# The last 128 near-key positions as stationary operand in an eight-core decoder block

## The chip, the cores and the metric

The kernel is one program on 8 cores of one Trainium2 chip. Every core runs the same instructions on its own 128 output positions of a sequence of 1024, and no core waits for another. The metric is device microseconds of the slowest core; lower is better. Engines are named as in the profile: PE (TensorE), with PEld for its weight loads, DVE (VectorE), ACT (ScalarE), POOL (GpSimd) and SP, whose queue issues nearly all loads.

## The reference

A decoder block: three groups of dilated window attention beside gated linear attention, then a gated FFN. What bears on this case is the first group (window 128, dilation 1), of which each core needs keys and values for the last 640 of its 1024 gathered positions:

```
h = rmsnorm(x, norm1_g[layer])
proj = h @ w_in[layer]
aq, ak, av, gq, gk, gv, gr, glr, ga, gb = jnp.split(proj, IN_SPLIT_POINTS, axis=-1)
aq = partial_rope(aq.reshape(B, S, ATTN_HEADS, ATTN_HEAD_DIM), cos, sin)
ak = partial_rope(ak.reshape(B, S, ATTN_HEADS, ATTN_HEAD_DIM), cos, sin)
scores = jnp.einsum('brhnqd,brhnkd->brhnqk', qb, kk).astype(jnp.float32) * (Dh ** -0.5)
```

`partial_rope` rotates the first 32 of a head's 128 features. `ak` for this group is a product of 640 positions by 1024 features with a 1024 by 512 weight (4 heads of 128).

## The kernel before

Every float32 product is made of three fp32r products: high part of the weight by low part of the activations, high by high, low by high. Weights stream in *units* of 512 KB (128 x 1024 values) through SP's queue into a ring of buffers. ACT rounds a unit to its high part (L1091, semaphore `rounded`), DVE subtracts it for the low part (L1422, `split`), PE multiplies and adds 1 to `multiplied`, which lets SP refill the buffer. `LAST[name]` is the last unit of a named weight; `group_done(eng, name)` waits for `multiplied` to reach it.

The order on each engine is the order in which the code issues. Around the change PE runs these steps:

1. `keys("k0", ...)`, the near keys: 4 units, 8 slabs of 128 input features (k = 0 to 7). For each slab and head the *weight* is stationary and the 640 positions move. The result is k transposed: 128 features of a head in the partitions, positions along the free axis, 4 x 640 values in the five PSUM banks 3 to 7 as one flat strip. A matmul cannot cross a bank of 512 values, so `pieces` cuts each head's 640 columns in two: 512+128, 384+256, 256+384, 128+512. That makes 4 heads x 3 products x 2 pieces = 24 matmuls a slab, at L608. Slab k waits for `ht_ready` k+1, the normed input of this slab (ACT `round_all` L1127, DVE `split_all` L1455).
2. Between slabs stand small steps: after slab 1 `turn_last_queries` (4 transposes, L619), after 2 `second_probs` (8 transposes), after 3 `low_rank` (L763, waits for ACT's copy `turned_copied`), after 4 `second_output` (L717), after 6 `spread_rstd` (L628, waits for DVE's `diag_ready`), after 7 `fold_low_rank` (L773).
3. `values("v0", ...)`: 8 slabs of 15 matmuls, each 512 columns wide with the positions stationary (L585 to L587), into the same banks 3 to 7. Each bank waits at the first slab for `k_read`, that is, until DVE has read the keys out of it. Before slab 1 stands `gate_logits(0)` (L798, two matmuls, waits for `glr_ready`), before slab 5 `near_scores` (L808, waits for `k_ready`, the rotated keys, and `z_read`), before slab 7 `turn_near_probs`.

DVE's side is `rotate_keys("k0", ...)`: after `group_done` two reads of the banks (L1466, two heads each, 1280 values a partition, times the row scale `rstd_b`), then `split_low_rank` (L1576, after ACT's `glr_t` copy L1235), then the rotation of 32 partitions by 2560 values in four instructions (L1471, L1473, L1476, L1481), the last of which gives `k_ready`. Then `split_until(LAST["v0"])` and `mask_scores`, which waits for the near scores.

ACT's side: `rstd_b` (L1231) after the spread, `round_gate(0)`, then `glr_t` (L1235) after the fold, then `soft_gate(0)` (L1243, after `gate_logits(0)`), the last unit of v0, `round_gate(1)`, and the exponentials of the near scores.

Further on, PE carries the rest of the block. SP holds its queue twice on the way: until DVE's `b_cum_ready` 8 (L430) and until the unit `gk3` is multiplied (L450); after that it runs against the buffers that PE frees.

Of the kernel before, what the change touches and what calls it, by code (L numbers as in the profile page):

```python
# [22 lines left out]
ALU = mybir.AluOpType  # L23
# [7 lines left out]
P = 128  # L31
# [10 lines left out]
NEAR = S - NEAR0  # L42
NEAR_T = NEAR // P
BAND = 2 * P
BLOCK = P // 4
# [143 lines left out]
def block_program(nc):  # L189
# [25 lines left out]
    with ExitStack() as ctx:  # L215
        base = -(-nc.sbuf_base // 64) * 64

        def sb(name, at_kb, shape, dtype=F32):
            return nc.alloc_sbuf_tensor_at(name, shape, dtype, offset=base + int(at_kb * 1024))

        def sem(name):
            return ctx.enter_context(nc.semaphore(name))
# [14 lines left out]
        rope0 = sb("rope0", 148, [ROPE, 2, NEAR])  # L237
        mask0 = sb("mask0", 153, [P, BAND])
        at_hi = sb("at_hi", 128, [P, HEADS, KC, P], F32R)
        at_lo = sb("at_lo", 144, [P, HEADS, KC, P], F32R)  # L240
# [110 lines left out]
        def banks(b, n):  # L351
            return ps[:, b:b + n, :].rearrange("p b n -> p (b n)")
# [20 lines left out]
        q_copied, q_roped, q_turned, q_ready = sem("q_copied"), sem("q_roped"), sem("q_turned"), sem("q_ready")  # L373
        k_read, k_ready, v_ready = sem("k_read"), sem("k_ready"), sem("v_ready")
        scores_done, scores_masked = sem("scores_done"), sem("scores_masked")
        neg_ready, probs_ready = sem("neg_ready"), sem("probs_ready")
# [3 lines left out]
            sem(n) for n in ("below_ready", "lift_ready", "attn_ready", "attn_turned", "attn_rounded", "attn_split"))  # L380
        glr_weighted, glr_done, glr_copied, glr_scaled, glr_folded, glr_hi_ready, glr_ready = (
            sem(n) for n in ("glr_weighted", "glr_done", "glr_copied", "glr_scaled", "glr_folded", "glr_hi_ready",
                             "glr_ready"))
# [20 lines left out]
            sem(n) for n in ("x3_ready", "squared_f", "summed_f", "root_f", "rstdf_ready", "x3g_ready", "out_stored"))  # L404
        down_done, squared_l = sem("down_done"), sem("squared_l")
        out_ready = [sem(f"out_ready{n}") for n in range(2)]
# [142 lines left out]
        def _(pe):  # L549
# [226 lines left out]
            def spread_rstd():  # L776
# [7 lines left out]
            pe.wait_ge(v_ready, 4)  # L784
            keys("k0", 4, HEADS, NEAR, 3,
                 lambda k, first, width: ht_hi[:, k, NEAR0 + first:NEAR0 + first + width],
                 lambda k, first, width: ht_lo[:, k, NEAR0 + first:NEAR0 + first + width],
                 features_ready=ht_ready, after={1: turn_last_queries, 2: second_probs, 3: low_rank, 4: second_output, 6: spread_rstd,
                        7: fold_low_rank})
            pe.wait_ge(o_copied, 2)  # L790
# [22 lines left out]
            def turn_near_probs():  # L813
# [257 lines left out]
        def _(act):  # L1071
# [333 lines left out]
        def _(dve):  # L1405
# [54 lines left out]
            def rotate_keys(name, first_bank, n, kt, width, per_token, rope, rot, after_sin=None, after_cos=None,  # L1460
                            after_read=None, read_by=(slice(0, HEADS),)):

                group_done(dve, name)
                src = banks(first_bank, HEADS * width // HALF).rearrange("p (h n) -> p h n", h=HEADS)
                for heads in read_by:
                    dve.tensor_tensor(kt[:, heads, :], src[:, heads, :], over(per_token, heads.stop - heads.start, width),  # L1466
                                      ALU.mult).then_inc(k_read, 1)
                if after_read is not None:
# [103 lines left out]
            def split_low_rank():  # L1572

                dve.wait_ge(glr_hi_ready, 1)
# [11 lines left out]
            dve.wait_ge(rows_done, 1)  # L1586
            rotate_keys("k0", 3, 4, k0, NEAR, rstd_b[:, NEAR0:S], rope0, rot0, after_read=split_low_rank,
                        read_by=(slice(0, 2), slice(2, HEADS)))

# [274 lines left out]
            for n in range(2):  # L1864
# [6 lines left out]
            dve.wait_ge(x3_ready, 3)  # L1871
            dve.tensor_tensor_reduce(square[:, last], x2[:, last], x2[:, last], 1.0, 0.0, ALU.mult, ALU.add,
                                     ssf[:, 2:3]).then_inc(squared_l, 1)
            dve.wait_ge(squared_l, 1)
            dve.wait_ge(squared_f, 2)
# [126 lines left out]
```

## Time and profile before

| | |
|---|---|
| time, median of 3 runs | 435.32 us (434.66 to 461.05) |
| the profiled execution's own time | 435.47 us |
| its span (core 3, the slowest) | 433.7 us |
| spans of the eight cores | 430.6 to 433.7 us |
| mean granted TensorE clock of the cores | 0.996 to 0.999 |
| near keys on PE | about 86.6 to 126.9 us |
| v0 on PE | 128.9 to 159.8 us |

The span lies 1.8 us inside the profiled execution's time. A row of the timeline gives start, duration, engine, line, operation, tiles and shapes; the bracket behind it is the engine's idle time before the row and what ended it. Matmul durations are modelled and overlap, so the pace of PE is read from the distance between starts and not from durations.

### The profile page before, as it was taken

Reading aid. Unit: us, or ns where it says so; the run is one execution under the profiler, and the core shown is the slowest. Engines: PE = TensorE matmul, PEld = TensorE weight load, DVE = VectorE, ACT = ScalarE, POOL = GpSimd, SP = SyncE. Lnnn points to the kernel's source line nnn. Section 1 sums busy time; section 2 is a strip of 40 time slices with the busy share of each in tenths; the row PEclk is TensorE's granted clock in tenths of the full one; section 3 lists DMA queues with packets and bytes.
Section 4 is the critical chain, followed back from the end, with each engine's and each line's share of the span. In section 5 each row is a group of like instructions: output and inputs, shape, how many; then the busy total and the mean of one; then the engine's idle time right before and its main releaser. Section 6 shows DMA issues by size and latency. Waiting matters only on the chain.

```text
span 433.7 us, 5969 instructions; the slowest of 8 cores (430.6 to 433.7 us)
## 1 busy us (share of the span) xinstructions
PE 420.5 (97%) x2242; PEld 351.5 (81%) x2242; DVE 333.6 (77%) x455; ACT 285.3 (66%) x400; POOL 24.3 (6%) x40
## 2 busy tenths in 40 slices
PE   8999999999999999989999999999999999999994
PEld 6978988886978777878888898888887788888873
DVE  2668879765469596797958678865999999998884
ACT  4766678658824186366758657657767977886683
POOL 1520000000200000100300002000000000000001
PEclk9999999999999999999999999999999999999998
DMA  7999999997732100104929999999999999999931
GB/s 188 257 347 312 337 317 319 269 324 192 204 84 65 50 7 2 30 2 117 292 60 336 314 304 319 333 333 318 311 323 332 335 317 333 326 331 331 317 142 49
DMA packets 29085, 102.77 MB, mean 237 GB/s; under 512 B 3584, under 2 KB 3712, under 8 KB 29056
## 3 DMA queue, kind: packets, MB, share of 16 engines
q1 hardware_dynamic: 27216, 96.62, 70.4%
q10 hardware_dynamic: 1152, 4.19, 3.3%
q0 software_dynamic: 688, 1.58, 1.3%
q8 instruction: 18, 0.29, 0.3%
q14 instruction: 11, 0.09, 0.1%
HBM read 101.85 MB, written 0.52 MB: 236 GB/s over the span
## 4 chain that ended last, share of the span: by engine, by line
PE 70%; DMA 14%; DVE 6%; ACT 5%; issue 2%; SPq 1%; ACTq 0%; DVEq 0%
PE ps L608 14%; DMA raw<-wstream 14%; PE ps L944 8%; PE ps L562 7%; PE ps L564 7%; PE ps L563 7%; PE ps L585 4%; DVE wbuf L1422 4%; PE ps L587 4%; PE ps L586 4%; PE ps L957 2%; ACT wbuf L1091 2%; PE ps L619 2%; PE ps L1052 2%; PE ps L1054 1%
## 5 line engine op out<-in xcount | busy, mean ns | idle before, releaser
L1422 DVE TENSOR_TENSOR wbuf<-raw,wbuf 128x1024 fp32r<-128x1024 f32 x170 | 201.7, 1230 | 37.5 <-ACT wbuf L1091 36.5
L1091 ACT ACTIVATE wbuf<-raw 128x1024 fp32r<-128x1024 f32 x170 | 171.5, 1056 | 37.9 <-DMA raw<-wstream 27.3
L562 PE MATMUL ps<-wbuf,h_hi 128*128 128x512 f32 x168 | 66.6, 396 | 0.5 <-DVE h_lo L1790 0.4
L564 PE MATMUL ps<-wbuf,h_lo 128*128 128x512 f32 x168 | 65.5, 390 | 0.0
L563 PE MATMUL ps<-wbuf,h_hi 128*128 128x512 f32 x168 | 65.5, 390 | 0.0
L608 PE MATMUL ps<-ht_hi,wbuf 128*128 128x512 f32 (+3 forms) x256 | 60.0, 356 | 0.0
L608 PEld LDWEIGHTS ps<-ht_hi,wbuf 128*128 128x128 f32 x256 | 44.3, 188 | 6.7
L562 PEld LDWEIGHTS ps<-wbuf,h_hi 128*128 128x128 f32 x168 | 31.6, 188 | 8.2 <-DVE h_lo L1790 1.3
L608 PE MATMUL ps<-ht_lo,wbuf 128*128 128x512 f32 (+3 forms) x128 | 37.1, 371 | 0.4 <-DVE ht_lo L1455 0.4
L564 PEld LDWEIGHTS ps<-wbuf,h_lo 128*128 128x128 f32 x168 | 31.5, 188 | 6.7
L563 PEld LDWEIGHTS ps<-wbuf,h_hi 128*128 128x128 f32 x168 | 31.6, 188 | 6.1
L944 PE MATMUL ps<-at_hi,wbuf 128*128 128x512 f32 (+3 forms) x128 | 34.0, 356 | 0.0
L944 PEld LDWEIGHTS ps<-at_hi,wbuf 128*128 128x128 f32 x128 | 22.8, 189 | 3.4
L608 PEld LDWEIGHTS ps<-ht_lo,wbuf 128*128 128x128 f32 x128 | 21.7, 189 | 4.4 <-issue 1.5
L944 PE MATMUL ps<-at_lo,wbuf 128*128 128x512 f32 (+1 forms) x64 | 22.4, 351 | 0.0
L1052 PE MATMUL ps<-wbuf,hid_hi 128*128 128x512 f32 x40 | 16.6, 416 | 0.0
L1152 ACT ACTIVATE p<-p,stats 128x256 f32<-128x256 f32 x12 | 6.0, 501 | 15.8 <-DVE stats L1492 15.8
L585 PE MATMUL ps<-wbuf,ht_hi 128*128 128x512 f32 x40 | 15.9, 396 | 0.1
L1054 PE MATMUL ps<-wbuf,hid_lo 128*128 128x512 f32 x40 | 15.7, 393 | 0.0
L1053 PE MATMUL ps<-wbuf,hid_hi 128*128 128x512 f32 x40 | 15.6, 390 | 0.0
L586 PE MATMUL ps<-wbuf,ht_hi 128*128 128x512 f32 x40 | 15.6, 390 | 0.0
L587 PE MATMUL ps<-wbuf,ht_lo 128*128 128x512 f32 x40 | 15.6, 390 | 0.0
(261 smaller groups left out, 682.2 us busy)
## 6 DMA issues: line engine op xcount, KB each, us to landing
raw<-wstream SPq DMA_DIRECT2D x162, 512.0 KB, 13.7
xt_raw<-xt SPq DMA_DIRECT2D x8, 512.0 KB, 15.9
x_all<-xtok ACTq DMA_DIRECT2D x8, 512.0 KB, 6.5
raw<-xblk SPq DMA_DIRECT2D x8, 512.0 KB, 12.6
x_raw<-x3t SPq DMA_DIRECT2D x4, 256.0 KB, 8.1
x<-xtok SPq DMA_DIRECT2D x1, 512.0 KB, 8.9
gain_sb<-gain SPq DMA_DIRECT2D x1, 512.0 KB, 11.1
gainf_sb<-gainf SPq DMA_DIRECT2D x1, 512.0 KB, 13.2
```

The costliest lines, as they stand in the source:

```text
L562: pe.matmul(dst, x_hi[:, k, :], w_lo[:, kk, :], start=first, stop=False)
L563: pe.matmul(dst, x_hi[:, k, :], w_hi[:, kk, :], start=False, stop=False)
L564: mm = pe.matmul(dst, x_lo[:, k, :], w_hi[:, kk, :], start=False, stop=last)
L585: pe.matmul(bank(b), x_hi(k, t), w_lo[:, kk, :], start=(k == 0), stop=False)
L586: pe.matmul(bank(b), x_hi(k, t), w_hi[:, kk, :], start=False, stop=False)
L587: mm = pe.matmul(bank(b), x_lo(k, t), w_hi[:, kk, :], start=False, stop=(k == KC - 1))
L608: mm = pe.matmul(flat[:, at:at + m], a[:, kk, cols], x(k, at - h * width, m), start=at // HALF not in opened, stop=(k == KC - 1 and a is w ...
L944: mm = pe.matmul(dst[:, :, q:P], a[:, t, :], s[:, :, t, q:P], start=(t == 0 and s is at_lo), stop=(t == KC - 1 and a is x_lo), skip_group_ ...
L1052: pe.matmul(bank(4 + half), x_hi, w_lo[:, kk, :], start=first, stop=False)
L1054: mm = pe.matmul(bank(4 + half), x_lo, w_hi[:, kk, :], start=False, stop=last)
L1091: act.activation(rounded_or_low[WHI[u]][:, :], raw[RAW[u]][:, :], ACT.Copy).then_inc(rounded, 1)
L1422: dve.tensor_tensor(rounded_or_low[RAW[u]][:, :], raw[RAW[u]][:, :], rounded_or_low[WHI[u]][:, :].bitcast(F32), ALU.subtract).then_inc(spl ...
```

## The change

The near keys get a loop of their own, `near_keys`. The first 512 positions are done as before, weight stationary, but each head now has one whole PSUM bank (3 to 6), so that a product is one matmul of 512 columns. The last 128 positions (`TAIL0` on) are the *stationary* operand, and the weight's 512 columns (all four heads) move into bank 7: 3 matmuls. A slab thus has 15 matmuls of 512 columns. The tail in bank 7 comes out with positions in the partitions, so it has to be turned: ACT copies it to `k_tail` with the row scale (semaphore `tail_copied` 1), PE transposes its four heads into bank 2 behind `gate_logits(0)` (`tail_turned`), and ACT copies bank 2 into the last 128 columns of `k0` (`tail_copied` 2). DVE reads 1024 values twice in place of 1280, and waits for `tail_copied` 2 between `split_low_rank` and the rotation. v0 now waits at its banks for `k_read` 3, 3, 4, 4 and, at bank 7, `tail_copied` 1.

```diff
+            def near_keys(after):
+                for j in range(4):
...
+                        for h in range(HEADS):
+                            cols = slice(h * HD, (h + 1) * HD)
+                            for a, x in ((w_hi, ht_lo), (w_hi, ht_hi), (w_lo, ht_hi)):
+                                pe.matmul(bank(3 + h), a[:, kk, cols], x[:, k, NEAR0:TAIL0],
+                                          start=(k == 0 and x is ht_lo), stop=(k == KC - 1 and a is w_lo))
+                        for x, a in ((ht_lo, w_hi), (ht_hi, w_hi), (ht_hi, w_lo)):
+                            mm = pe.matmul(bank(7), x[:, k, TAIL0:S], a[:, kk, :], start=(k == 0 and x is ht_lo),
+                                           stop=(k == KC - 1 and a is w_lo))
...
+            def logits_and_tail():
+                gate_logits(0)
+                pe.wait_ge(rstd_ready_b, 1)
+                pe.wait_ge(tail_copied, 1)
+                turn([k_tail[:, h * HD:(h + 1) * HD] for h in range(HEADS)], turn_in(2), tail_turned)
...
-            values("v0", [(3 + t, k_read, 3 if t < 2 else 4) for t in range(NEAR_T)],
+            values("v0", [(3, k_read, 3), (4, k_read, 3), (5, k_read, 4), (6, k_read, 4), (7, tail_copied, 1)],
...
-                   {1: lambda: gate_logits(0), 5: near_scores, 7: turn_near_probs})
+                   {1: logits_and_tail, 5: near_scores, 7: turn_near_probs})
...
+            group_done(act, "k0")
+            act.activation(k_tail[:, :], bank(7), ACT.Copy, scale=rstd_tok[:, KC - 1:KC]).then_inc(tail_copied, 1)
             act.wait_ge(glr_folded, 1)
-            act.activation(glr_t[:, :], banks(0, 2), ACT.Copy).then_inc(glr_hi_ready, 1)
+            act.activation(glr_t[:, :], banks(0, 2), ACT.Copy).then_inc(glr_copied, 1)
+            act.wait_ge(tail_turned, 1)
+            act.activation(k0[:, :, HALF:NEAR], bank(2).rearrange("p (h n) -> p h n", h=HEADS), ACT.Copy)\
+                .then_inc(tail_copied, 1)
...
+            def low_rank_and_tail():
+                split_low_rank()
+                dve.wait_ge(tail_copied, 2)
+
+            rotate_keys("k0", 3, 4, k0, NEAR, rstd_b[:, NEAR0:TAIL0], rope0, rot0, after_read=low_rank_and_tail,
+                        read_by=(slice(0, 2), slice(2, HEADS)), read_width=HALF)
```

Two semaphores are given up for the two new ones (`glr_hi_ready` and `squared_l`); their waits stand on counters that were there already.

The end of the near keys on PE, from the last head of slab 7 to the first matmul of v0. Before:

```order
L608 MATMUL ps<-ht_lo,wbuf_94 128x128
L608 MATMUL ps<-ht_lo,wbuf_94 128x512
L608 MATMUL ps<-ht_hi,wbuf_94 128x128
L608 MATMUL ps<-ht_hi,wbuf_94 128x512
L608 MATMUL ps<-ht_hi,wbuf_113 128x128
L608 MATMUL ps<-ht_hi,wbuf_113 128x512
L773 MATMUL ps<-glr_full,fold 128x512 [waits glr_scaled,o_copied]
L773 MATMUL ps<-glr_full,fold 128x512
L585 MATMUL ps<-wbuf_114,ht_hi 128x512 [waits k_read,split,o_copied]
```

and in the changed kernel:

```order
L800 MATMUL ps<-ht_lo,wbuf_94 128x512
L800 MATMUL ps<-ht_hi,wbuf_94 128x512
L800 MATMUL ps<-ht_hi,wbuf_113 128x512
L803 MATMUL ps<-wbuf_94,ht_lo 128x512
L803 MATMUL ps<-wbuf_94,ht_hi 128x512
L803 MATMUL ps<-wbuf_113,ht_hi 128x512
L776 MATMUL ps<-glr_full,fold 128x512 [waits glr_scaled,o_copied]
L776 MATMUL ps<-glr_full,fold 128x512
L588 MATMUL ps<-wbuf_114,ht_hi 128x512 [waits k_read,split,o_copied]
```

The first operand behind the arrow moves, the second is stationary. The 128-column pieces are gone, and three matmuls of 512 moving weight columns close the slab.

PE from the last bank of v0's slab 0 to slab 1. Before:

```order
L585 MATMUL ps<-wbuf_114,ht_hi 128x512 [waits k_read]
L586 MATMUL ps<-wbuf_95,ht_hi 128x512
L587 MATMUL ps<-wbuf_95,ht_lo 128x512
L798 MATMUL ps<-glr_t,gate_parts 128x512 [waits glr_ready,gate_split]
L798 MATMUL ps<-glr_t,gate_parts 128x512
L585 MATMUL ps<-wbuf_114,ht_hi 128x512
```

and in the changed kernel:

```order
L588 MATMUL ps<-wbuf_114,ht_hi 128x512 [waits tail_copied]
L589 MATMUL ps<-wbuf_95,ht_hi 128x512
L590 MATMUL ps<-wbuf_95,ht_lo 128x512
L820 MATMUL ps<-glr_t,gate_parts 128x512 [waits glr_ready,gate_split]
L820 MATMUL ps<-glr_t,gate_parts 128x512
L622 MATMUL ps<-ident,k_tail 128x128 [waits tail_copied,rstd_ready_b]
L622 MATMUL ps<-ident,k_tail 128x128 x3
L588 MATMUL ps<-wbuf_114,ht_hi 128x512
```

Four transposes are added behind the logits, and the bank's wait is on ACT's copy.

ACT over the same stretch. Before:

```order
L1231 ACTIVATE rstd_b<-ps 128x1024 [waits rows_done]
L1226 ACTIVATE gate_parts<-gate_raw 128x128 [waits gate_loaded]
L1235 ACTIVATE glr_t<-ps 128x1024 [waits glr_folded]
L1243 ACT_TABLE_LOAD [waits z_done]
L1243 ACTIVATE soft<-ps,vecs 128x1024 [waits neg_bias_ready]
L1091 ACTIVATE wbuf_93<-raw_60 128x1024 [waits loaded3,multiplied]
```

and in the changed kernel:

```order
L1260 ACTIVATE rstd_b<-ps 128x1024 [waits rows_done]
L1255 ACTIVATE gate_parts<-gate_raw 128x128 [waits gate_loaded]
L1264 ACTIVATE k_tail<-ps,stats 128x512 [waits multiplied]
L1266 ACTIVATE glr_t<-ps 128x1024 [waits glr_folded]
L1268 ACTIVATE k_134<-ps 128x4x128 [waits tail_turned]
L1277 ACT_TABLE_LOAD [waits z_done]
L1277 ACTIVATE soft<-ps,vecs 128x1024 [waits neg_bias_ready]
L1120 ACTIVATE wbuf_93<-raw_60 128x1024 [waits loaded3,multiplied]
```

One copy is added ahead of `glr_t` and one behind it; the second stands ahead of the soft gate.

## Rows read from the trace of the kernel before

**Rows 1.** The page: busy time and share of the span, then the chain by engine.

```profile
PE 420.5 (97%) x2242; PEld 351.5 (81%) x2242; DVE 333.6 (77%) x455; ACT 285.3 (66%) x400; POOL 24.3 (6%) x40
...
PE 70%; DMA 14%; DVE 6%; ACT 5%; issue 2%; SPq 1%; ACTq 0%; DVEq 0%
```

**Rows 2.** Stretches of PE: us, busy (x), granted clock, DMA share, GB/s.

```profile
113.60:117.53 3.93, 3.93 (x27) 1.00 0.65 200
117.53:121.35 3.82, 3.82 (x25) 1.00 0.60 167
...
132.80:146.50 13.70, 13.70 (x61) 1.00 0.26 73
```

**Rows 3.** Timeline: PE at the end of slab 6 of the near keys.

```profile
117.56 0.46 PE L608 MATMUL ps<-ht_lo,wbuf 128*128 128x512 f32 x2
...
118.54 0.51 PE L608 MATMUL ps<-ht_lo,wbuf 128*128 128x384 f32 x2
...
121.38 0.59 PE L628 MATMUL ps<-diag,ones 128*128 128x512 f32 x1
```

**Rows 4.** Timeline: slabs 1 to 3 of the near keys, ACT and PE.

```profile
91.25 0.57 PE L608 MATMUL ps<-ht_lo,wbuf 128*128 128x512 f32 x2 [0.42 <-DVE ht_lo L1455]
...
95.18 0.60 PE L619 MATMUL ps<-ident,q_tok 128*128 128x128 f32 x4
...
95.82 0.60 ACT L1139 ACTIVATE q_t<-ps 128x512 f32<-128x512 f32 x1 [0.91 <-PE ps L619]
...
103.39 1.00 ACT L1214 ACTIVATE pt<-ps 128x1024 f32<-128x1024 f32 x1
...
104.44 3.64 PE L763 MATMUL ps<-xt_raw,glr_w 128*32 128x512 f32 x32
```

**Rows 5.** Timeline: what `diag_ready` and the fold wait for, ACT and DVE.

```profile
116.51 1.06 ACT L1117 ACTIVATE x_all<-x_all 128x1024 f32<-128x1024 f32 x1 [0.71 <-DMA x_all<-xtok]
...
117.57 0.58 ACT L1219 ACTIVATE o<-ps 128x512 f32<-128x512 f32 x1
...
118.61 1.22 DVE L1552 TENSOR_TENSOR diag<-ident,stats 128x1024 f32<-128x1024 f32 x1
...
123.30 1.03 ACT L1231 ACTIVATE rstd_b<-ps 128x1024 f32<-128x1024 f32 x1 [4.00 <-PE ps L628]
...
124.36 1.22 DVE L1581 TENSOR_TENSOR glr_full<-glr_full,rstd_b 128x1024 f32<-128x1024 f32 x1 [2.62 <-ACT rstd_b L1231]
```

**Rows 6.** Timeline: from the end of the near keys to the soft gate.

```profile
127.21 2.89 DVE L1466 TENSOR_TENSOR k<-ps,rstd_b 128x1280 f32<-128x1280 f32 x2 [1.00 <-PE ps L608]
...
128.85 0.47 PE L585 MATMUL ps<-wbuf,ht_hi 128*128 128x512 f32 x1
...
130.13 1.23 DVE L1576 TENSOR_TENSOR glr_t<-ps,glr_t 64x1024 fp32r<-64x1024 f32 x1
...
133.07 1.28 ACT L1243 ACT_TABLE_LOAD   x1 [3.21 <-PE ps L798]
```

**Rows 7.** Timeline: the rotation on DVE, and the scores that wait for it.

```profile
131.40 3.19 DVE L1471 STREAM_SHUFFLE rot<-k 32x2560 f32<-32x2560 f32 x1
...
140.21 2.81 DVE L1481 TENSOR_TENSOR k<-k,rot 32x2560 f32<-32x2560 f32 x1
...
146.51 1.72 PE L808 MATMUL ps<-k,q_t 128*32 128x256 f32 x28
...
148.52 0.42 DVE L1488 CUSTOM_DVE_ANT_0 p<-ps,mask 128x256 f32<-128x256 f32 x1 [4.36 <-PE ps L808]
```

**Rows 8.** The chain of work in order of time: start, us, what.

```profile
95.34 0.45 PE ps L619 x4
...
398.48 20.02 DMA raw<-wstream
```

**Rows 9.** What SP's queue waited for: us in total, times, longest.

```profile
SPq L450 <- PE ps L608: 17.6, 1, 17.6
```

**Rows 10.** All engines by stretch: PE, PEld, DVE, ACT, POOL busy; clock, DMA share, GB/s.

```profile
220.00:225.00 5.00, 5.00 (x24) 4.14 (x23) 2.62 (x3) 2.31 (x3) 0.00 (x0) 1.00 0.04 9
...
240.00:250.00 10.00, 9.94 (x48) 8.36 (x48) 6.14 (x7) 5.91 (x7) 0.00 (x0) 1.00 1.00 318
```

More of the change, by code:

```diff
@@ L43 @@
 NEAR_T = NEAR // P
+TAIL0 = S - P
 BAND = 2 * P
@@ L238, in block_program @@
         mask0 = sb("mask0", 153, [P, BAND])
+        k_tail = sb("k_tail", 176, [P, HEADS * HD])
         at_hi = sb("at_hi", 128, [P, HEADS, KC, P], F32R)
@@ L380, in block_program @@
             sem(n) for n in ("below_ready", "lift_ready", "attn_ready", "attn_turned", "attn_rounded", "attn_split"))
-        glr_weighted, glr_done, glr_copied, glr_scaled, glr_folded, glr_hi_ready, glr_ready = (
-            sem(n) for n in ("glr_weighted", "glr_done", "glr_copied", "glr_scaled", "glr_folded", "glr_hi_ready",
+        glr_weighted, glr_done, glr_copied, glr_scaled, glr_folded, glr_ready = (
+            sem(n) for n in ("glr_weighted", "glr_done", "glr_copied", "glr_scaled", "glr_folded",
                              "glr_ready"))
@@ L784, in _ @@
             pe.wait_ge(v_ready, 4)
[L785 to L789, printed above, removed]
+            def near_keys(after):
+                for j in range(4):
+                    n = FIRST["k0"] + j
+                    unit_ready(n)
+                    w_hi, w_lo = halves(n, 2)
+                    for kk in range(2):
+                        k = 2 * j + kk
+                        pe.wait_ge(ht_ready, k + 1)
+                        for h in range(HEADS):
[6 more added lines that the diff above has]
+                                           stop=(k == KC - 1 and a is w_lo))
+                        if kk == 1:
+                            mm.then_inc(multiplied, 1)
+                        if k in after:
+                            after[k]()
+            near_keys({1: turn_last_queries, 2: second_probs, 3: low_rank, 4: second_output, 6: spread_rstd,
+                       7: fold_low_rank})
             pe.wait_ge(o_copied, 2)
@@ L1460, in rotate_keys @@
             def rotate_keys(name, first_bank, n, kt, width, per_token, rope, rot, after_sin=None, after_cos=None,
-                            after_read=None, read_by=(slice(0, HEADS),)):
+                            after_read=None, read_by=(slice(0, HEADS),), read_width=SUB):
                 group_done(dve, name)
-                src = banks(first_bank, HEADS * width // HALF).rearrange("p (h n) -> p h n", h=HEADS)
+                src = banks(first_bank, HEADS * read_width // HALF).rearrange("p (h n) -> p h n", h=HEADS)
                 for heads in read_by:
-                    dve.tensor_tensor(kt[:, heads, :], src[:, heads, :], over(per_token, heads.stop - heads.start, width),
-                                      ALU.mult).then_inc(k_read, 1)
+                    dve.tensor_tensor(kt[:, heads, 0:read_width], src[:, heads, :],
+                                      over(per_token, heads.stop - heads.start, read_width), ALU.mult).then_inc(k_read, 1)
                 if after_read is not None:
@@ L1572, in split_low_rank @@
             def split_low_rank():
-                dve.wait_ge(glr_hi_ready, 1)
+                dve.wait_ge(glr_copied, 2)
                 low = slice(P // 2, P)
@@ L1871, in _ @@
             dve.wait_ge(x3_ready, 3)
-            dve.tensor_tensor_reduce(square[:, last], x2[:, last], x2[:, last], 1.0, 0.0, ALU.mult, ALU.add,
-                                     ssf[:, 2:3]).then_inc(squared_l, 1)
-            dve.wait_ge(squared_l, 1)
+            link(dve.tensor_tensor_reduce(square[:, last], x2[:, last], x2[:, last], 1.0, 0.0, ALU.mult, ALU.add,
+                                          ssf[:, 2:3]))
+            follow()
             dve.wait_ge(squared_f, 2)
```

5 lines of the change are left out of this document (2 added, 3 removed).

## The prediction

> **What bounds the kernel now.** I read the page first. PE is busy 97% of the span and carries 70% of the chain that ended last; transfers carry 14% of it [rows 1]. So time taken out of PE's stream can shorten the kernel, wherever PE does not wait for somebody else afterwards. Next the stretches of PE's own: one slab of the near keys takes 3.93 and 3.82 us (slabs 5 and 6), at a granted clock of 1.00, while four slabs of v0, 60 matmuls of 512 columns, take 13.70 us [rows 2]. Then the timeline, for every place where PE waits while it does the near keys, and for what hangs on their end. There are three such places ahead of v0. Slab 1 starts at 91.25 after an idle 0.42 us, on DVE's `ht_lo`. The low-rank product starts at 104.44, at the moment at which ACT's copy of the turned probabilities (103.39, 1.00 us) is done [rows 4]. And the spread at 121.38 [rows 3] needs `diag`, which is done at 118.61 + 1.22 = 119.83 [rows 5]: today 1.5 us early. Last the chain in order of time and SP's waits, for the second half.
>
> **What is removed.** A slab has 24 matmuls and 24 weight loads for 4 x 3 x 640 = 7680 columns; afterwards 15 of 512, which are 7680 columns too. The saving is all in what a matmul costs beside its columns. The first head of slab 6 takes 118.54 - 117.56 = 0.98 us for three pairs of 512 and 128 columns [rows 3]; three of 640 columns at v0's pace would be less: v0 has 13.70 / 60 = 0.228 us for 512 columns [rows 2]. Fifteen at that pace are 3.42 us. The mean slab is (3.93 + 3.82) / 2 = 3.88, so a slab saves 0.46 us, eight of them 3.7 us. That the tail has the positions stationary and the weight moving changes nothing, since v0 has the same form. Here I weigh a rule. The rows say that a pair of 512 and 128 columns costs 0.33 us, 0.10 more than one of 512 [rows 2, 3], and that the same columns in more pieces cost more. The Trainium skill, TensorE: Matmul & The Clock Gate, section Back-to-back issue gap, has N/2.4 + 2.5 ns between warm matmuls, by which nine matmuls fewer save 0.02 us a slab and 0.2 us in all, against 3.7 us by the rows. The trace does not agree with that formula at this pace; the rows decide the sum, and the formula's result stands below as a rival.
>
> **What of it stays.** I go along PE.
> - Slab 0: ends sooner, and PE waits for the same `ht_lo`; slab 1 starts at 91.25 as before [rows 4]. Saved 0.
> - Slab 1: 0.46. The four turns behind it (95.18), and with them ACT's `q_t` (95.82, idle 0.91 us on these turns), move up by it, and ACT runs on from there without a gap as long as any up to 103.39 [rows 4]. So the low-rank product starts 0.46 earlier. Slabs 2 and 3 finish 0.92 us sooner still, but PE spends that waiting for ACT. Saved so far 0.46.
> - Slabs 4, 5, 6: 1.38 more, 1.84 in all. PE would reach the spread at 119.54. `diag` is ready at 119.83 less what ACT's squares move up. They can move up 0.46, unless the last row tile holds them: it was already waited for 0.71 us at 116.51 [rows 5]. Between 0 and 0.3 us are lost here; I take 0.15.
> - Slab 7: 0.46. The fold behind it needs `glr_scaled`, which comes 1.03 + 1.22 and some 0.05 us of hand-over after the spread (123.30, 124.36) [rows 5]; the new slab lasts 3.42. Covered.
>
> So the fold and v0 begin 1.84 - 0.15 + 0.46 = 2.15 us earlier. v0's first bank waits for DVE's first read, which today takes 2.89 / 2 us from 127.21 and ends just ahead of 128.85 [rows 6]; with 1024 values instead of 1280 it gets shorter. Bank 7 waits for ACT's new copy: 128 x 512 out of PSUM takes 0.58 us at L1219 [rows 5], and ACT is idle until the fold is done. Both cost nothing; without that cover, each would delay v0 by its own length.
>
> **What is added.** On PE four transposes, 0.45 us by the chain's row for the same four [rows 8]. Net 2.15 - 0.45 = 1.70 us, if the rotated keys are in time. The wait added on DVE is the sharp one. Behind DVE's wait for the turned tail stand the rotation, the split of v0's last unit and the near mask. Before, the rotation began at 131.40, 2.55 us after v0's first matmul at 128.85, and was over at 140.21 + 2.81 = 143.02 [rows 6, 7], 14.17 us after v0's start. PE came to the near scores at 146.51, 17.66 us after it [rows 7]. Afterwards: ACT saw the logits at 133.07, 4.22 us after v0's start [rows 6]; four turns 0.45, the second copy 0.6 (like `q_t`, 0.60) [rows 4], a hand-over of 0.1. The rotation starts 5.4 us after v0's start, 2.85 later than before, and is over at 17.0. PE comes at 17.66 + 0.45 = 18.1. About 1.1 us of the 3.5 us cushion are left, so the wait is hidden by v0's slabs 1 to 4. The price without that cover is 1 us for 1 us. What is late next: the soft gate, 1.05 us later on ACT against v0's start, but it begins at 133.07 [rows 6] and is first asked for at the near scores, 13 us on; and DVE's split of v0's last unit (about 1.2 us, like L1576 [rows 6]), done 18.2 us after v0's start, for slab 6, which comes behind the scores and slab 5, some 5 us after PE's 18.1. `glr_t` is not delayed: ACT's first copy lies inside the fold.
>
> **Does it reach the end?** From the near scores to about 222 us PE, DVE and ACT hand work to each other (the mask waited 4.36 us for PE's scores [rows 7]), so all of them move up together. The transfers are then restarted by PE: SP sat 17.6 us on L450 until PE had done `gk3` [rows 9], the core moved 9 GB/s at 220 to 225 us and 318 at 240 to 250 [rows 10]. From there the queue is full until the last unit, issued at 398.48, lands 20.02 us later [rows 8]. The full stretch starts earlier by what PE is earlier, so its end should be too.
>
> The sum against the profiled execution's own time: 435.47 - 1.70 = 433.77. That execution lies 0.15 above the median of the runs, 435.32, so against the median 433.6 us.
>
> **The rivals.**
> - *Only columns count* (the formula of the rule, as a mechanism of this kernel: weight loads and extra pieces are hidden behind the 7680 columns). Slabs would keep 3.88 us, and 0.45 us of turns would be added: 435.8. Against it stand 0.98 us for the first head and 0.228 for 512 columns [rows 2, 3]; for it, that busy times of PE are modelled. Chance 0.08.
> - *Given back downstream*: the full stretch of transfers does not start earlier, or other waits between 160 and 222 us do not move, and PE's lead is spent waiting. For it: transfers have 14% of the chain [rows 1] and the end hangs on one [rows 8]. Against it: PE releases them. About 435.3, no change. Chance 0.17.
> - *More than the sum*: the slabs at 0.55 saved each, and diag in time. Five slabs count: 2.75 - 0.45 = 2.3, so 433.0; should part of slabs 2 and 3 be kept as well, up to 3.2 us, 432.1. Chance 0.15.
> - *Slower*: the turned tail comes late. The place is the near scores, which wait for `k_ready`; the first 1.1 us of lateness are free, the next 1.7 us eat the gain, so from 2.8 us on it decides. It would take a tail path of 8.2 us from v0's start instead of 5.4, for instance if ACT is held between its two copies. 4 us late would give 436.5. Chance 0.05.
> - My forecast, 433.1 to 434.4: chance 0.55.
>
> **How the numbers follow.** The likeliest gives 433.6. From 432.3 to 436.0 the range holds the forecast, the no-gain cases and most of the larger gain; the bound of the unknown copy, half or twice 0.6 us, is inside the cushion. Two per cent, 8.7 us, is about what a measurement of this kernel can tell from no change. No case comes near it on the fast side (0.01), and only a stall that none of the rows shows would on the slow side (0.03), so within 2% has 0.96.
>
> **What would show it.** In the changed kernel: a slab of the near keys at 3.4 us (if 3.8, only columns count); the low-rank product near 104.0 and a wait ahead of it; the spread near 119.7; v0's first matmul near 126.7; the rotation starting 5.4 us after that; the near scores near 144.8 with no idle time ahead of them; L450's release 1.7 us earlier than before; the last unit landing near 416.8. If the scores wait for `k_ready`, or the last unit lands at 418.5 all the same, the step on cover or the one on transfers is wrong.

## The result, and the profile after

The changed kernel takes 433.83 us (median of 17 runs; the kernel before, on the same chip, 435.5 over 17 runs). The ratio is 0.9959, with a 95% interval of 0.9942 to 0.9976: 1.8 us less, between 1.0 and 2.5. The forecast was 433.6, 1.7 us less. Two later comparisons of the same two kernels on another chip gave 0.9944 (0.9932 to 0.9956) and 0.9957 (0.9936 to 0.9978). Some executions of every kernel ran at a lower granted clock on part of the cores (450 us and more), and all ratios and averages leave these out.

The time is that of the slowest core, and it scatters by a microsecond or two. Where a difference is smaller than that, I also give the span averaged over all cores and executions. On the later chip it was 431.34 and 431.47 us before and 429.05 and 429.28 after: 2.2 to 2.3 us less.

The page of the profiled execution is of its slowest core, core 0, at 433.5 us; the execution itself took 435.35. This core is not typical: the other seven span 429.2 to 431.3, and the medians of the two groups of four cores went from 431.9 and 431.5 to 430.2 and 430.0. What held core 0 comes further down. First the page, busy times and the chain by engine:

```profile
PE 419.0 (97%) x2174; PEld 347.8 (80%) x2174; DVE 335.7 (77%) x455; ACT 283.4 (65%) x402; POOL 24.1 (6%) x40
...
PE 78%; DVE 8%; DMA 6%; ACT 5%; issue 1%; SPq 1%; ACTq 0%; POOL 0%; DVEq 0%
```

PE is as full as before [rows 1], with 68 matmul records fewer (2242 to 2174; 72 pieces fewer and 4 transposes more are in the program). Now the near keys and what follows, from the timeline of core 0 (start, duration, engine, line, operation, shapes; in brackets the idle time and what ended it):

```profile
91.19 0.50 PE L800 MATMUL ps<-ht_lo,wbuf 128*128 128x512 f32 x1 [0.96 <-DVE ht_lo L1489]
...
94.72 0.60 PE L622 MATMUL ps<-ident,q_tok 128*128 128x128 f32 x4
...
95.36 0.60 ACT L1168 ACTIVATE q_t<-ps 128x512 f32<-128x512 f32 x1 [0.54 <-PE ps L622]
...
102.92 1.00 ACT L1243 ACTIVATE pt<-ps 128x1024 f32<-128x1024 f32 x1
...
103.98 2.35 PE L766 MATMUL ps<-xt_raw,glr_w 128*32 128x512 f32 x20 [0.93 <-ACT pt L1243]
```

Slab 1 starts where it did (91.25 in [rows 4]), after a longer wait. The four turns start 0.46 us earlier than in [rows 4], and with them ACT and the low-rank product, ahead of which PE now waits 0.93 us. Next, the stretches of slab 5 and slab 6 (PE, PEld, DVE, ACT and POOL busy; clock, DMA share, GB/s), for [rows 2]:

```profile
112.82:116.32 3.50, 3.50 (x18) 2.91 (x17) 1.45 (x2) 3.49 (x9) 2.24 (x4) 1.00 0.77 225
116.32:119.72 3.40, 3.40 (x16) 2.82 (x15) 2.55 (x7) 1.66 (x4) 0.00 (x0) 1.00 0.64 174
```

A slab takes 3.50 and 3.40 us instead of 3.93 and 3.82. The rest of the way to the near scores, again from the timeline of core 0, for [rows 3, 5 to 7]:

```profile
117.30 1.22 DVE L1586 TENSOR_TENSOR diag<-ident,stats 128x1024 f32<-128x1024 f32 x1
...
119.72 1.88 PE L631 MATMUL ps<-diag,ones 128*128 128x512 f32 x4
...
124.89 1.88 PE L776 MATMUL ps<-glr_full,fold 128*128 128x512 f32 x4
125.09 0.69 ACT L1264 ACTIVATE k_tail<-ps,stats 128x512 f32<-128x512 f32 x1 [2.23 <-PE ps L803]
125.19 2.36 DVE L1500 TENSOR_TENSOR k<-ps,rstd_b 128x1024 f32<-128x1024 f32 x2 [0.64 <-PE ps L803]
...
130.53 0.60 PE L622 MATMUL ps<-ident,k_tail 128*128 128x128 f32 x4
131.16 0.60 ACT L1268 ACTIVATE k<-ps 128x512 f32<-128x512 f32 x1 [3.33 <-PE ps L622]
...
131.83 3.13 DVE L1505 STREAM_SHUFFLE rot<-k 32x2560 f32<-32x2560 f32 x1
...
140.57 2.81 DVE L1515 TENSOR_TENSOR k<-k,rot 32x2560 f32<-32x2560 f32 x1
...
144.71 1.93 PE L830 MATMUL ps<-k,q_t 128*32 128x256 f32 x32
```

`diag` is done at 118.52, 1.2 us ahead of the spread. The rotation is over at 143.38 and PE comes to the scores at 144.71 without an idle time: a cushion of 1.33 us is left. From the low-rank product on, the starts of these steps relative to each other are the same in every core of these two profiles to a few hundredths, so they show more than the whole time does. As distances, all from the timelines (before: core 3, after: core 0):

| stretch on PE | before | after | gained |
|---|---|---|---|
| slab 1 to low-rank product | 13.19 | 12.79 | 0.40 |
| low-rank product to spread | 16.94 | 15.74 | 1.20 |
| spread to v0's first matmul | 7.47 | 6.84 | 0.63 |
| v0's first matmul (126.56) to near scores | 17.66 | 18.15 | -0.49 |
| sum | | | 1.74 |

The table starts at slab 1, where both of these cores wait for DVE's `ht_lo`. Most cores do not. Before, cores 4 to 7 go from slab 0 into slab 1 without a wait and take 7.82 us from the first matmul of the near keys to the four turns (8.11 to 8.51 in cores 0 to 3); afterwards cores 2, 3, 4, 6 and 7 take 7.00 to 7.04 (7.70 to 8.26 in the other three). Core 4 before:

```profile
86.25 0.64 PE L608 MATMUL ps<-ht_lo,wbuf 128*128 128x512 f32 x2
...
94.07 0.60 PE L619 MATMUL ps<-ident,q_tok 128*128 128x128 f32 x4
```

and core 2 in the changed kernel:

```profile
86.71 0.58 PE L800 MATMUL ps<-ht_lo,wbuf 128*128 128x512 f32 x1
...
93.75 0.60 PE L622 MATMUL ps<-ident,q_tok 128*128 128x128 f32 x4
```

In such a core slab 0 saves its 0.4 us too: 0.8 us up to the turns, and 2.1 us with the last three rows of the table. From the turns to the low-rank product every core takes 9.25 or 9.26 us, before and after: this is where the savings of slabs 2 and 3 are lost.

From the scores on nothing changed where nothing disturbed a core: 34.8 to 35.4 us to ACT's `attn_hi`, 40.8 more to the load behind `gk3` (L450, now L453), and 209.5 to 210.1 more to the end of the core's span, before and after alike; the exception before is core 3 with 211.3, and after core 0 in the first two. Over this last stretch, up to 425 us, PE has the same three idle times in every core of both profiles, 0.18, 0.22 or 0.23 and 0.36 to 0.42 us, each for DVE. Core 3 before has one more:

```profile
421.35 0.44 PE L619 MATMUL ps<-ident,hidden 128*128 128x128 f32 x2 [0.80 <-DVE hidden L1853]
```

### The profile page after: what moved, and what is told of

The parts are those of the page before. It is cut to its first block, busy times and chain, and to the rows that moved or that the text cites. A ratio compares the mean times of both kernels' runs of the same rounds, so it can differ in the third digit from the quotient of the medians.

```text
span 433.5 us, 5837 instructions; the slowest of 8 cores (429.2 to 433.5 us)
## 1 busy us (share of the span) xinstructions
PE 419.0 (97%) x2174; PEld 347.8 (80%) x2174; DVE 335.7 (77%) x455; ACT 283.4 (65%) x402; POOL 24.1 (6%) x40
## 4 chain that ended last, share of the span: by engine, by line
PE 78%; DVE 8%; DMA 6%; ACT 5%; issue 1%; SPq 1%; ACTq 0%; POOL 0%; DVEq 0%
PE ps L611 10%; PE ps L565 9%; PE ps L567 9%; PE ps L566 9%; PE ps L973 8%; DMA raw<-wstream 5%; DVE wbuf L1456 4%; PE ps L588 4%; PE ps L590 4%; PE ps L589 4%; PE ps L800 3%; PE ps L986 2%; PE ps L1083 2%; PE ps L1081 2%; PE ps L1082 2%; PE ps L622 2%
## 5 line engine op out<-in xcount | busy, mean ns | idle before, releaser
L1120 ACT ACTIVATE wbuf<-raw 128x1024 fp32r<-128x1024 f32 x170 | 168.7, 1053 | 21.7 <-DMA raw<-wstream 11.7
L611 PE MATMUL ps<-ht_hi,wbuf 128*128 128x512 f32 x128 | 35.0, 396 | 0.0
L611 PEld LDWEIGHTS ps<-ht_hi,wbuf 128*128 128x128 f32 x128 | 24.6, 192 | 5.5
L611 PE MATMUL ps<-ht_lo,wbuf 128*128 128x512 f32 x64 | 21.2, 413 | 0.0
L800 PE MATMUL ps<-ht_hi,wbuf 128*128 128x512 f32 x64 | 19.8, 391 | 0.0
L1361 ACT ACTIVATE ah_hi<-ps,vecs 128x512 fp32r<-128x512 f32 x8 | 5.5, 686 | 16.1 <-PE ps L973 16.1
L588 PE MATMUL ps<-wbuf,ht_hi 128*128 128x512 f32 x40 | 16.0, 399 | 0.0
L1414 ACT ACTIVATE silu_g<-ps,stats 128x256 f32<-128x256 f32 x11 | 5.2, 472 | 16.4 <-PE ps L567 16.4
L1083 PE MATMUL ps<-wbuf,hid_lo 128*128 128x512 f32 x40 | 15.7, 392 | 0.0
```

Source lines behind the costliest of these rows:

```text
L588: pe.matmul(bank(b), x_hi(k, t), w_lo[:, kk, :], start=(k == 0), stop=False)
L611: mm = pe.matmul(flat[:, at:at + m], a[:, kk, cols], x(k, at - h * width, m), start=at // HALF not in opened, stop=(k == KC - 1 and a is w ...
L800: pe.matmul(bank(3 + h), a[:, kk, cols], x[:, k, NEAR0:TAIL0], start=(k == 0 and x is ht_lo), stop=(k == KC - 1 and a is w_lo))
L1083: mm = pe.matmul(bank(4 + half), x_lo, w_hi[:, kk, :], start=False, stop=last)
L1120: act.activation(rounded_or_low[WHI[u]][:, :], raw[RAW[u]][:, :], ACT.Copy).then_inc(rounded, 1)
```

## The experiments

Each kernel is the changed one with one edit, all_three with three. Ratios are to the kernel before on the same chip. The distances on PE that the table above uses are given for each as medians of the eight cores; in the changed kernel these are 15.74 (low-rank product to spread), 6.83 and 18.13.

**What a piece costs (cut_all).** Heads 0 to 2 of every slab get two matmuls again:

```diff
-                                pe.matmul(bank(3 + h), a[:, kk, cols], x[:, k, NEAR0:TAIL0],
-                                          start=(k == 0 and x is ht_lo), stop=(k == KC - 1 and a is w_lo))
+                                for at, m in (((0, 384), (384, 128)) if h < 3 and k in range(KC) else ((0, HALF),)):
+                                    pe.matmul(bank(3 + h)[:, at:at + m], a[:, kk, cols],
+                                              x[:, k, NEAR0 + at:NEAR0 + at + m],
+                                              start=(k == 0 and x is ht_lo and at == 0),
...
```

> The changed kernel with heads 0 to 2 of each slab of the near keys cut again into a piece of 384 and one of 128 columns (9 of 15 matmuls), so 24 matmuls a slab for the same 7680 columns; the tail stays turned. Theory (a piece costs time of its own): a slab lasts 3.8 to 3.9 us, the near scores come 2.1 to 2.4 us later than in the changed kernel, and the time is about 436.0, half a microsecond above the kernel before (the four transposes). Rival, only columns count: a slab stays at 3.4 us and the time at 433.8.

Measured: 435.14 us, ratio 1.0029 (1.0017 to 1.0041), 1.3 us *above* the kernel before. The three slabs between low-rank product and spread take 17.38 us, 1.64 more than uncut: 0.55 a slab, 61 ns for each of the 9 added matmuls, more than the 0.40 that a slab of the kernel before had over the new one. That kernel has as many matmuls a slab, but six pieces of 128 columns where this one has nine, so the half microsecond above the kernel before that I expected was too little. Slab 6 in the timeline of its core 2, where a row of x4 is two pairs (117.44 to 118.01):

```profile
117.44 0.74 PE L801 MATMUL ps<-ht_hi,wbuf 128*128 128x384 f32 x4
118.01 0.45 PE L801 MATMUL ps<-ht_lo,wbuf 128*128 128x384 f32 x2
...
119.73 0.45 PE L801 MATMUL ps<-ht_lo,wbuf 128*128 128x512 f32 x1
120.02 0.63 PE L801 MATMUL ps<-ht_hi,wbuf 128*128 128x512 f32 x2
120.49 0.39 PE L806 MATMUL ps<-wbuf,ht_lo 128*128 128x512 f32 x1
```

A pair of 384 and 128 columns takes 0.285 us, one matmul of 512 in the uncut part 0.23. The columns are the same, so the rival "only columns count" falls.

**Which piece costs (cut_half).** The same edit with `((0, 256), (256, 256))`.

> The changed kernel with heads 0 to 2 of each slab cut into two pieces of 256 columns instead of 384 and 128; 24 matmuls a slab. With 384 and 128 the three slabs from the low-rank product to the spread took 1.64 us more than uncut, 61 ns for each extra matmul. Theory A (every extra matmul costs the same): again 1.6 us, 17.4 from low-rank product to spread. Theory B (only a 128-column piece costs, since it streams for less time than a weight load takes): 0.3 to 0.5 us, about 16.1.

Measured, one profile: 16.08 us from low-rank product to spread, 0.34 above uncut, 13 ns for each added matmul. Slab 6 in the timeline of its core 2:

```profile
116.89 0.64 PE L801 MATMUL ps<-ht_hi,wbuf 128*128 128x256 f32 x4
117.36 0.40 PE L801 MATMUL ps<-ht_lo,wbuf 128*128 128x256 f32 x2
117.61 0.64 PE L801 MATMUL ps<-ht_hi,wbuf 128*128 128x256 f32 x4
118.08 0.40 PE L801 MATMUL ps<-ht_lo,wbuf 128*128 128x512 f32 x1
```

Two of 256 take 0.24 us, only 0.01 more than one of 512. So it is mainly the 128-column piece that costs, not the number of matmuls; theory B. A third reading, that unequal pieces cost, can be read off the kernel before, whose heads 1 and 2 are cut into 384 and 256. Head 1 starts at 118.54 [rows 3]; head 3 in the same timeline:

```profile
120.36 0.50 PE L608 MATMUL ps<-ht_lo,wbuf 128*128 128x128 f32 x2
```

Six pairs in 1.82 us are 0.303 us for 640 columns, where v0's pace would give 0.285: 0.02 for an unequal cut without a narrow piece. By the same reckoning the pair of 512 and 128 (0.327) costs 0.04, and the pair of 384 and 128 above 0.06.
**Which slabs count (cut_023).** The cut of cut_all with `k in (0, 2, 3)`.

> The same cut, in slabs 0, 2 and 3 alone. Theory (the savings of these three slabs are spent waiting for the low part of slab 1's input and for ScalarE's copy ahead of the low-rank product): PE's idle time ahead of the low-rank product shrinks from 0.93 us to about 0.1, that ahead of slab 1 from 0.96 to 0.5, the near scores start where they do in the changed kernel (within 0.2 us), and the time stays at 433.8 (within 0.4). Rival (all eight slabs count alike): scores 1.3 us later, time 435.1.

Measured: 432.72 us, ratio 0.9965 (0.9951 to 0.9978), the changed kernel's within the intervals. It is 0.0064 (2.8 us) below cut_all from the same chip and the same runs of before, and 2.74 us by the averaged span (429.70 against 432.44): the other five slabs at 0.55 make 2.75. PE has no idle time ahead of the low-rank product any more:

```profile
103.10 3.21 PE L766 MATMUL ps<-xt_raw,glr_w 128*32 128x512 f32 x28
```

From the turns to it the cores take 9.34 or 9.35 us instead of 9.25. So of 1.1 us added in slabs 2 and 3 all but 0.1 vanishes in the wait for ACT, as the prediction had it. Slab 0 is another matter. Its first matmul, slab 1 and the turns in the timeline of core 0:

```profile
86.17 0.58 PE L801 MATMUL ps<-ht_lo,wbuf 128*128 128x384 f32 x2
...
90.33 0.40 PE L801 MATMUL ps<-ht_lo,wbuf 128*128 128x512 f32 x1
...
93.75 0.60 PE L622 MATMUL ps<-ident,q_tok 128*128 128x128 f32 x4
```

Seven cores of eight take 7.58 us here, against 7.00 to 7.04 in the undisturbed cores of the changed kernel, and do not wait ahead of slab 1; only core 3 does (0.43 us). So in most cores the pieces of slab 0 are paid in full, and the theory missed this. The averaged spans say the same, though from two chips. cut_023 gains 1.60 us on the kernel before, the changed kernel 2.2 to 2.3, and cut_all loses 1.14, which is 3.3 to 3.4 above the changed kernel or six slabs at 0.55.

**The cushion ahead of the scores (late_5).** ACT delays the copy that completes the keys:

```diff
+            for _ in range(5):
+                link(act.activation(k_tail[:, :], bank(2), ACT.Copy))
+                follow()
             act.activation(k0[:, :, HALF:NEAR], bank(2).rearrange("p (h n) -> p h n", h=HEADS), ACT.Copy)\
```

> The changed kernel with five idle copies of bank 2 into k_tail on ScalarE, one behind the other, ahead of the copy that completes the keys; 3.3 to 3.8 us. Theory (the cushion ahead of the near scores is 1.3 us): the near scores wait for the rotated keys and start 2.1 to 2.5 us later than in the changed kernel, the time rises by as much, to 436.0 to 436.3. Rival (the cushion is larger, or the lead is given back downstream anyway): time within 0.4 of 433.8.

Measured: 434.66 us, ratio 1.0015 (1.0006 to 1.0024). The copies made the rotation 3.15 us late (8.40 us behind v0's first matmul instead of 5.25), a little less than expected; the scores start 20.14 after v0 instead of 18.13. In the timeline of core 0, the end of the rotation and the scores:

```profile
141.66 2.81 DVE L1518 TENSOR_TENSOR k<-k,rot 32x2560 f32<-32x2560 f32 x1
```

```profile
144.62 2.00 PE L830 MATMUL ps<-k,q_t 128*32 128x256 f32 x21 [1.97 <-DVE k L1518]
```

3.15 us of lateness, 2.0 us of delay: 1.1 to 1.2 us are free and the rest is paid one for one at the scores. It reaches the end as well: the averaged span is that of the kernel before on the same chip (431.34 and 431.30), where the changed kernel lies 2.2 to 2.3 us below it on another. This is the rival "slower" in its place, and at 3.1 us of lateness it has just decided; the prediction had put that point at 2.8.

**The price of the turns (no_turn, no_turn_2).** The four transposes are left out, and ACT copies `k_tail` into the keys as it is, so the last 128 keys are left in the wrong layout:

```diff
-                pe.wait_ge(rstd_ready_b, 1)
-                pe.wait_ge(tail_copied, 1)
-                turn([k_tail[:, h * HD:(h + 1) * HD] for h in range(HEADS)], turn_in(2), tail_turned)
...
-            act.wait_ge(tail_turned, 1)
-            act.activation(k0[:, :, HALF:NEAR], bank(2).rearrange("p (h n) -> p h n", h=HEADS), ACT.Copy)\
+            act.wait_ge(z_done, 1)
+            act.wait_ge(tail_copied, 1)
+            act.activation(k0[:, :, HALF:NEAR], k_tail[:, :].rearrange("p (h n) -> p h n", h=HEADS), ACT.Copy)\
```

> The changed kernel without the four transposes of the tail: ScalarE copies the tail into the keys as it is, so the last 128 keys are wrong in layout; all other work is done. Theory (the four transposes are the price of the new form, and the end follows PE): scores 0.45 us earlier against v0's start, time 433.8 - 0.45 = 433.35. Rival (the end hangs on the transfers and does not follow so small a lead): 433.8.

Measured: 430.68 us, ratio 0.9927 (0.9913 to 0.9942). Against the first ratio of the changed kernel that is 1.4 us, three times the expected 0.45, while v0 to scores is 17.64, only 0.49 shorter. The two ratios come from different chips, so I ran both again side by side.

> The changed kernel, a third time, as the yardstick for the run without turns beside it. Ratio to the kernel before between 0.994 and 0.996.

> The changed kernel without the four transposes of the tail (the last 128 keys stay in the wrong layout), against the yardstick on the same chip. Its first ratio was 0.9927, which lay 1.4 us under the changed kernel's first ratio from another chip, where its stretch from v0 to the near scores was only 0.50 us shorter. Theory (the transposes cost 0.5 us, the rest was the chip and the spread of the early stage): 0.5 us below the yardstick, within 0.5. Rival (they cost more than their own time somewhere): 1.2 us or more below it.

Measured: again_2 432.0 us, ratio 0.9957 (0.9936 to 0.9978); no_turn_2 431.31 us, ratio 0.9937 (0.9915 to 0.9958): 0.7 us by the medians, 0.9 by the ratios. v0 to scores is again 0.50 shorter. The intervals overlap, so the time of the slowest core does not settle whether it is 0.5 or 1.0; the distance does for the place itself, and no other stretch differs. The averaged span gives 0.67 us (428.61 against 429.28), with a scatter of 0.1 to 0.2, and against the kernel before the version without turns gains 2.87 us on the one chip and 2.86 on the other. So the 1.4 us came from comparing slowest cores of two chips, and the turns cost 0.5 to 0.7.

**Getting back what slabs 2 and 3 lost (again, early_pt).** The changed kernel once more as yardstick, and ACT's copy of the probabilities ahead of the second row of squares:

```diff
-                square_row(t)
-                round_all(3 + t)
                 if t == 1:
                     act.wait_ge(probs_turned, 2)
                     act.activation(pt12[:, :], banks(1, 2), ACT.Copy).then_inc(turned_copied, 1)
+                square_row(t)
+                round_all(3 + t)
```

> The changed kernel as it is, once more, as the yardstick of this chip for the runs beside it. Ratio to the kernel before 0.996 (0.9942 to 0.9976 the first time). By core: 15.7 us from the low-rank product to the spread, 6.84 from there to v0, 18.1 to the near scores, and 250.6 to 251 from the scores' hand-over to the end of the span less 35.

> The changed kernel with ScalarE's copy of the turned probabilities moved ahead of the second row of squares. Theory (slabs 2 and 3 of the near keys have 0.93 us of saving that is spent waiting for this copy): PE's idle time ahead of the low-rank product goes, and the near scores come 0.4 to 0.9 us earlier, less where the spread begins to wait for the diagonal (0.4 to 1.2 us of room): time 0.4 to 0.9 below the changed kernel. Rival (the transfers of the square rows hold the chain): no gain, and the wait shows up ahead of the spread.

Measured: again 431.57 us, ratio 0.9944 (0.9932 to 0.9956); early_pt 431.44 us, ratio 0.9946 (0.9925 to 0.9967). The slowest core shows no gain. The wait ahead of the low-rank product is gone, which starts 8.25 to 8.30 us behind the turns instead of 9.25; in four cores of eight a wait ahead of the spread stands in its place (low-rank product to spread 16.15 to 16.62 there, 15.7 in the other four). Core 6, with the row of ACT that delays `diag`:

```profile
101.60 3.64 PE L766 MATMUL ps<-xt_raw,glr_w 128*32 128x512 f32 x32
...
114.85 1.06 ACT L1146 ACTIVATE x_all<-x_all 128x1024 f32<-128x1024 f32 x1 [0.91 <-DMA x_all<-xtok]
...
118.22 1.12 PE L631 MATMUL ps<-diag,ones 128*128 128x512 f32 x2 [0.76 <-DVE diag L1586]
```

These four cores, and no other, wait 0.43 to 0.91 us for the transfer of the last row of squares, the cause that the rival named. The two slowest cores of the profile are among them. The averaged span is 0.5 us shorter than the yardstick's (428.53 against 429.05), but one of the six executions lies far from the rest, so take this as a sign only.

**The disturbed core (gate_first).** In the profiled changed kernel, core 0 lost 1.6 us between the scores and `attn_hi` and 1.6 more before `gk3`. ACT's wait for the fourth gate slice there:

```profile
181.17 0.31 ACT L1255 ACTIVATE gate_parts<-gate_raw 128x128 fp32r<-128x128 f32 x1 [8.32 <-DMA gate_raw<-wgate]
```

and PE's wait that follows from it, with the stretch around it:

```profile
193.68 1.72 PE L878 MATMUL ps<-q_far,k_end 128*128 128x128 f32 x8 [2.70 <-DVE k_mid L1722]
```

```profile
190.00:200.00 10.00, 7.30 (x35) 6.04 (x33) 7.13 (x22) 7.67 (x12) 0.80 (x3) 0.83 0.00 0
...
194.00:196.00 2.00, 2.00 (x10) 1.86 (x9) 0.49 (x2) 1.97 (x3) 0.80 (x3) 0.51 0.00 0
196.00:198.00 2.00, 2.00 (x9) 1.61 (x8) 1.19 (x2) 1.73 (x2) 0.00 (x0) 0.64 0.00 0
```

Core 1 in the same stretch, 1.46 us of wait and a clock of 1.00:

```profile
190.00:200.00 10.00, 8.54 (x49) 7.17 (x48) 7.63 (x21) 7.18 (x13) 0.80 (x3) 1.00 0.13 41
```

The load was 1.6 us late, PE idled 2.70 us, and the granted clock averaged 0.83 over the ten microseconds: 1.00 up to 194, 0.51 and 0.64 in the two stretches behind the gap, then 1.00 again, so for some three microseconds at 1.2 instead of 2.4 GHz. The load can start earlier:

```diff
+            pool.wait_ge(gate_split, 6)
+            load_gate(3)
             pool.wait_ge(attn_turned, 1)
             pool.dma_start(gla_mask[:, :, :], c_glamask).then_inc(gla_mask_loaded, 16)
-            pool.wait_ge(gate_split, 6)
-            load_gate(3)
```

> The changed kernel with the load of the fourth gate slice issued by GpSimd ahead of the mask load, instead of behind its wait for the turned attention. In one core of the profiled changed kernel this load came late: ScalarE waited 8.3 us for it, PE then waited 2.7 us and its granted clock fell to 0.83 for 10 us, and the core lost 3.2 us between the near scores and the load that follows gk3. Theory (this late load is what makes one core of eight the slowest): no core longer than 35.1 + 40.8 us over these two stretches, PE's wait of 1.1 to 1.5 us there gone, time 1 to 3 us below the changed kernel. Rival (the wait there comes from VectorE's chain): within 0.5.

Measured: 431.22 us, ratio 0.9938 (0.992 to 0.9957), 0.35 us below the yardstick by the medians and inside its interval. In the trace the step does what it should: `attn_hi` comes 31.0 us after the scores in all eight cores (34.7 to 35.0 in the yardstick), ACT no longer waits for the load, and scores to L453 is 74.5 us instead of 75.5 to 75.8. PE's wait ahead of L878 is gone in all eight; core 6:

```profile
189.02 1.05 PE L878 MATMUL ps<-q_far,k_end 128*128 128x128 f32 x8
```

That is 1.1 us for each core, and the averaged span shows just that: 427.97 against 429.05. In the profiled execution the slowest core's early stage hides it (low-rank product at 104.83 against 102.2 to 103.8 in the others). The expected 1 to 3 us of the slowest core were not shown, and the yardstick's profile has no disturbed core, so that the late load makes one core the slowest was not tested.

**All three (all_three).** Both of these, and DVE's split for slab 1 ahead of the last weight unit:

```diff
             split_all(0)
-            ahead("q0")
+            ahead("q0", AHEAD - 1)
             split_all(1)
+            ahead("q0")
```

> The changed kernel with both of these and with VectorE's split of the slab-1 input ahead of the last weight unit before it (PE waited 0.4 to 1.0 us for it). Theory: the gains add up to 2.0 to 4.5 us below the changed kernel. Rival: each shifts the wait to the next place and the sum is no more than that of the larger one.

Measured: 429.57 us, ratio 0.9895 (0.9882 to 0.9908), 2.1 us below the yardstick of the same chip (0.9944) by the ratios, 4.6 us below the kernel before. The intervals do not touch, so this is the fastest version here. The averaged span is 2.1 us below the yardstick's too (426.92 against 429.05). Scores to L453 again takes 74.5. The low-rank product starts at 101.5 in the median core, no earlier than in early_pt (101.6; 102.8 in the yardstick). What is new is that slabs 0 and 1 take 7.00 or 7.01 us in all eight cores, where three cores of the yardstick waited ahead of slab 1 and took 7.66 to 7.94, and that only one core waits ahead of the spread. The split for slab 1 was not run alone, so how the early gain divides between it and the copy is open. If the gains add, all_three less gate_first is 1.05 us and early_pt had 0.5 of it.

## Why the prediction was right in its sum, and which of its steps missed

The sum was 1.70 us, measured 1.8 (1.0 to 2.5) on the clock and 1.74 by the distances. By its terms:

- *A slab saves 0.46.* The mechanism held, the size was off: 0.40 by the three slabs together. The pace for 512 columns that I took (0.228) was right, 3.41 us for 15. But slab 5 takes 0.1 us more than slab 6 in both kernels (3.93 and 3.82, 3.50 and 3.40), as it stands behind a small step, and I had that share in the mean before and not in the 3.42 after.
- *Slab 0 saves nothing.* This step holds only for a core that waits for `ht_lo` ahead of slab 1, as core 3 does, from which I read it (91.25 before, 91.19 after in core 0). Four cores before and five after do not wait there and gain the 0.4 us as well, which cut_023 shows from the other side. The typical core gained 2.1 to 2.3 us, not 1.7.
- *Slabs 2 and 3 lost to the wait for ACT.* Held: PE waits 0.93 us ahead of the low-rank product (0.92 predicted), turns to low-rank product is 9.25 us before and after, and cut_023 takes 0.1.
- *0.15 lost ahead of the spread.* None was: no core of the first profile waited there. It was near, though: one core of again_2 took 16.44 from low-rank product to spread, 0.7 more than its neighbours, and early_pt ran into that wait at once.
- *The fold and DVE's read cost nothing.* This step missed a gain. I said v0's wait for the first read was covered; in truth v0 starts 0.19 us after that read ends, both before (127.21 + 1.45 = 128.66, v0 at 128.85 [rows 6]) and after (125.19 + 1.18 = 126.37, v0 at 126.56). The read is on the path, and 1024 values instead of 1280 make it 0.27 us shorter. Hence 0.63 gained from spread to v0, not 0.46.
- *Four turns, 0.45.* 0.49 to 0.50, by the distance and by no_turn.
- *The cushion.* Rotation 5.27 us after v0's start (5.4 predicted), over at 16.8 (17.0), scores at 18.15 (18.1). 1.33 us left by the trace, 1.1 to 1.2 by late_5, 1.1 predicted.
- *It reaches the end.* Yes, but not as I argued. I let the end hang on a full queue of transfers, from core 3 alone. It was the odd one: 211.3 us from L450 to its end, 209.5 to 210.3 in all other cores of every kernel but one (210.7 in early_pt). They run at PE's pace there: up to 425 us PE idles 0.8 us in sum, for DVE and for no transfer, and core 3 alone has the 0.80 us more that the rows above show. The chain of the changed kernel has 6% of transfers instead of 14%. The transfer of 398.48 was not the last either: SP issued weights until 404.8, and ACT rounded two more units behind it in core 3 (420.17 and 422.11); the last two roundings in core 0 of the changed kernel (419.44 and 422.28) wait for no transfer. So the landing time that I gave as a sign (416.8) was a sign of nothing; the end followed PE because PE was the bound there too.

From slab 1 on the errors nearly cancel: -0.06 on slab 1, -0.03 up to the spread (three smaller savings against the 0.15 that were not lost), +0.17 from spread to v0, -0.04 on the turns, 0.04 in sum. With slab 0 the sum for a typical core is 0.4 too small. That it met the time of the slowest core to 0.1 us is therefore in good part luck: the slowest core before was one that waits ahead of slab 1, and the slowest in the profile after was disturbed further on.

On the rule that I weighed: the Trainium skill, TensorE: Matmul & The Clock Gate, section Back-to-back issue gap, gives N/2.4 + 2.5 ns for isolated matmuls, which charges 2.5 ns for a further one. Here a further matmul costs 13 ns where pieces are 256 columns wide (cut_half) and 61 ns where one is 128 wide (cut_all). By that formula the pieces would have been worth 0.2 us in all, less than the four turns cost; the trace does not agree. The same section says that in a stream of weight loads and matmuls the spacing is set by both. The 61 ns of a narrow piece would fit that, but no run here shows the share of the load.

## What to carry to other kernels

Count the narrow matmuls, not the matmuls: a product that is cut into 128 columns and a rest costs 0.04 to 0.06 us more here, one cut in the middle 0.01. Put each saving in the stretch between two waits, and look in every core whether the wait is there: of eight slabs that got faster, six counted in most cores and five where slab 1 waits, and moving one wait away brought the next up in half of the cores. For changes of half a per cent read the distances between steps in every core, and the span averaged over cores and executions; the time of the slowest core carries two microseconds of the early stage.

## What the runs showed that I had not expected

- A late load in one core cost it twice: 1.6 us for the wait itself, and another 1.6 us while the granted clock was down behind a 2.70 us gap. Cores with gaps of 0.8 to 1.5 us at the same place lost nothing behind them (40.8 us to the load). A second core, core 2 of cut_all, shows both losses (36.1 and 42.4 us instead of 35 and 40.8) behind a gap of 2.09 us, with a clock of 0.50 from 196 to 198; core 0 of late_5 shows the first alone, with a gap of 0.98 us.
- Cores reach the low-rank product at times up to 2.6 us apart in one execution of one program (102.93 to 105.11 in the changed kernel, 103.24 to 105.85 in cut_all), and the last of them sets the time. From there on nearly all run the same distances.
